# One ring of weight slots from the last token projection on, and three more slots: a hybrid attention / DeltaNet / gated-MLP block on eight cores

## The chip, the cores and the metric

One Trainium2 chip, eight cores, each running the same program on its own 64 tokens (512 tokens in all; a core computes keys, values and the recurrent state over its whole causal prefix, and everything behind the attention for its own 64 tokens and a halo of 2). No core waits for another, but all read the same weights from HBM. The metric is the device time of one execution in microseconds, which is that of the slowest core; lower is better.

## The reference

`x` is 512 x 2048 in float32. The layer is

```
mod  = silu(c) @ w_ada + b_ada                 # 2048 -> 12288: shifts, scales, gates
h    = rms_norm(x) * (1 + scale) + shift
proj = h @ w_in                                # 8 FoX heads, 8 gated DeltaNet heads
o_a  = forgetting attention (softmax with forget gates), RMS-normed per head
o_b  = gated delta rule over conv + silu q/k/v, RMS-normed, times silu(gate)
y    = concat(o_a, o_b) @ w_out                # 2048 x 2048
x1   = x + gate_m * rms_norm(y)
h2   = rms_norm(x1) * (1 + scale_f) + shift_f
u    = causal conv (width 3) of h2 @ w_up      # 2048 x 11264
y2   = (silu(u_gate) * u_val) @ w_down         # 5632 x 2048
out  = x1 + gate_f * rms_norm(y2)
```

## The kernel before

**Weights.** Every weight is read once per core, in loads of 1 MB (128 partitions x 2048 float32). A load lands in a slot in SBUF and is used in two halves, called parts, of 1024 columns. For each part ScalarE copies the landed data to `w_hi` (`hi`, line 1038), VectorE subtracts to get `w_lo` (`lo`, line 1503; for some parts of the channel mixer GpSimd does it, line 1491), and TensorE multiplies with `w_hi` and `w_lo`. There are `N_PART` = 4 buffers of `w_hi` and `w_lo`, so `hi` of part p waits until TensorE has used part p - 4 (semaphore `w_used`). A slot is free once both its parts have their `w_lo` (`lo_done`).

**Order of the work.** Each engine runs one written-out order of instructions. Behind the projections of `w_in` come, in this order and partly interleaved: the attention of the second four FoX heads, with the last token projection (FoX keys and values over all tokens) and the first parts of the output projection woven between its heads; the rest of the output projection; the gate rows (diagonal matrices in `diag`, multiplied by ones, lines 950 and 1962); the norm, residual and second norm (`x1`, `h2`); and the channel mixer. The output projection takes 16 loads of `w_out`, called w_out loads 0 to 15 here, in the order of `OUT_ORDER`; its 32 parts are 2 per load. Parts 0 to 7 stand in the attention's `between_last` (matmul lines 908 to 912), parts 8 to 10 ahead of the turning of the last attention output, parts 11 to 31 behind it. ScalarE evacuates each quarter of the output (`out_evac`, line 1314); the last evacuation stands behind the `hi` of parts 34 and 35, which belong to the second load of the channel mixer. The four squares and the `rsqrt` of the last attention output (lines 1266, 1042, 1043) stand behind the `hi` of parts 6 to 10.

The channel mixer has 132 loads of `w_up` and `w_down` (lines 994 to 996 and 1012, 1013 on TensorE). It is worked in blocks; each is gate, value, and then the down projection of the block before, with the convolution on VectorE.

**Slots and SyncE.** SyncE issues all weight loads, in one order, and waits ahead of each until its slot is free. `MIX_LOADS` (line 121) is the order up to the output projection; its last part runs over the three slots of `raw`. So w_out load n is issued when load n - 3 has its `w_lo`. Behind these come the loads of the channel mixer (lines 509 to 521): eight slots of their own, `raw_ffn`, which lie over the mixer's memory and so wait until TensorE has used the last part of the token projections (`w_used` at least `2 * W_OUT`), and the three slots of `raw`: 11 slots in a ring.

```
MIX_LOADS += [("w", n) for n in range(W_OUT, W_FFN)]
...
sp.wait_ge(S["w_used"], 2 * W_OUT)
for n in range(len(ffn_order)):
    wn = W_FFN + n
    if n >= N_RAW_FFN:
        for part in (2 * (wn - N_RAW_FFN), 2 * (wn - N_RAW_FFN) + 1):
            sp.wait_ge(*lo_done(part))
```

`x_own` (the core's own rows of x, loaded by GpSimd's queue at line 1485 and used at line 1981), `y_hi`/`y_lo` (the attention output, read by the output projection) and `y2` (which also holds `diag`) stand in this stage too; `x_own` and `y2` have 2048 columns each, `y_hi` and `y_lo` together 2112.

Of the kernel before, what the change touches and what calls it, by code (L numbers as in the profile page):

```python
# [14 lines left out]
F32 = mybir.dt.float32  # L15
F32R = mybir.dt.float32r
ACT = mybir.ActivationFunctionType
# [6 lines left out]
OWN = T // CORES  # L24
# [4 lines left out]
KB = D // P  # L29
# [48 lines left out]
W_OUT = W_START[-1]  # L78
W_FFN = W_OUT + 16
# [4 lines left out]
N_W = W_FFN + 12 * NG  # L84
# [5 lines left out]
N_ADA0 = 8 * N_FIRST  # L90
# [5 lines left out]
def behind(i):  # L96

    return [("ada", n) for n in range(ADA_UPTO[i] - ADA_BEHIND[i], ADA_UPTO[i])]
# [9 lines left out]
MIX_LOADS = []  # L108
# [9 lines left out]
        N_KV_SLOT_END = MIX_LOADS.index(("w", _t + 4))  # L118
for _i in range(1, 16):
    MIX_LOADS += [("w", W_START[U_FOX] + _i)] + behind(16 + _i)  # L120
MIX_LOADS += [("w", n) for n in range(W_OUT, W_FFN)]
N_RAW, N_RAW_OWN, N_PART = 3, 8, 4
N_EARLY, N_KV_SLOT = 4, 4
N_RAW_FFN = N_RAW_OWN + N_RAW
MIX_AT = {x: i for i, x in enumerate(MIX_LOADS)}

A_PARTS = [(0, 0), (0, 1), (1, 0), (2, 0), (2, 1), (1, 1), (3, 0), (3, 1), (4, 0), (5, 0), (5, 1), (4, 1)]
# [5 lines left out]
def part_of(part):  # L133

    return A_PARTS[part] if part < 2 * N_A else (part // 2, part % 2)
# [8 lines left out]
MIX_SLOT = []  # L144
# [14 lines left out]
def parts_end(wn):  # L159

    return A_PARTS.index((wn, 1)) + 1 if wn < N_A else 2 * wn + 2


def conv_at(kind, h):

    if h >= 4:
        return 2 * h + (kind == "v")
    return h if kind == "k" else 4 + h


def ada_full(n):
# [33 lines left out]
def build(nc, I, consts, tmask, out):  # L205
# [5 lines left out]
    with ctx:  # L211
        def sb(name, cols, dt=F32, where=None):
            return (where or ctx).enter_context(nc.sbuf_tensor(name, [P, cols], dt))
# [7 lines left out]
        st = sb("st", 48)  # L221
        raw = sb("raw", N_RAW * 2048)
# [31 lines left out]

        ffm = ExitStack()
        raw_ffn = sb("raw_ffn", N_RAW_OWN * 2048, F32, ffm)
        y_hi = sb("y_hi", KB * NT, F32R, ffm)
        y_lo = sb("y_lo", KB * NT, F32R, ffm)
        x_own = sb("x_own", D, F32, ffm)
        x1 = sb("x1", D, F32, ffm)  # L260
        gm_row = sb("gm_row", D, F32, ffm)
# [8 lines left out]
        y2 = sb("y2", D, F32, ffm)  # L270
# [6 lines left out]
        G = [ctx.enter_context(nc.psum_tensor(f"G{b}", [P, T], F32)) for b in range(5)]  # L277
# [28 lines left out]
        def cs(c, n=P):  # L306
# [2 lines left out]
        ident, ones, eps, one = cs(C_ID), cs(C_ONE), cs(C_EPS, 1), cs(C_EPS + 1, 1)  # L309

        names = """cst_in rows_in1 rows_in2 small_in own_in fab_in fab_stored
            raw0 raw1 raw2 raw3 raw4 raw5 raw6 raw7 raw8 raw9 raw10 rawf0 rawf1 rawf2 rawf3 rawf4 rawf5 rawf6 rawf7 rawf8 rawf9 rawf10
            hi_ready lo_ready lo_pool w_used ada_step ada_sum_done ada_taken
            x_in0 x_in1 x_in2 x_in3 cleared vec_t vec_ready cond_ready x_scaled xt_done xn_ready
            mod_ready h_scaled h_shifted h_hi_done h_ready
# [14 lines left out]
        rawf_in = [S[f"rawf{b}"] for b in range(N_RAW_FFN)]  # L330
        crow_in = [S[f"crow{b}"] for b in range(4)]

        def xs(tile, k, a=0, b=T):
# [9 lines left out]

            return kvb[g][:, (2 * h + j) * T + a:(2 * h + j) * T + b]

        def ffn_slot(slot):

            return (raw_ffn, slot) if slot < N_RAW_OWN else (raw, slot - N_RAW_OWN)

        def mix_place(at):  # L350

            slot = MIX_SLOT[at]
            if slot < N_RAW:
                return raw[:, slot * 2048:(slot + 1) * 2048]
            slot -= N_RAW
            if slot < N_EARLY:
                return raw_early[:, slot * 2048:(slot + 1) * 2048]
            slot -= N_EARLY
            return kvb[slot // 2][:, (slot % 2) * 2048:(slot % 2 + 1) * 2048]

        def mix_landed(at):

            dmas = [2 if m < ("ada", N_ADA0) and m[0] == "ada" else 1 for m in MIX_LOADS]
            return raw_in[MIX_SLOT[at]], 16 * sum(dmas[a] for a in range(at + 1) if MIX_SLOT[a] == MIX_SLOT[at])

        def ffn_place(wn):

            at = wn - W_FFN
            tile, slot = ffn_slot(at % N_RAW_FFN)
            return tile[:, slot * 2048:(slot + 1) * 2048]  # L370

        def landed(wn):

            if wn < W_FFN:
                return mix_landed(MIX_AT["w", wn])
            at = wn - W_FFN
            return rawf_in[at % N_RAW_FFN], 16 * (at // N_RAW_FFN + 1)

        def src_of(part):

            wn, half = part_of(part)
            place = mix_place(MIX_AT["w", wn]) if wn < W_FFN else ffn_place(wn)
            return place[:, half * 1024:(half + 1) * 1024]

        def acc_free(u):
# [51 lines left out]
        ffn_order = []  # L437
# [9 lines left out]
        def ffn_load(wn):  # L447
            return ffn_order[wn - W_FFN]
# [21 lines left out]
        @block.sync  # L470
        def _(sp):
            def mix_load(at):

                kind, n = MIX_LOADS[at]
                if MIX_SLOT[at] in MIX_SLOT[:at]:
                    before, m = MIX_LOADS[max(a for a in range(at) if MIX_SLOT[a] == MIX_SLOT[at])]
                    if before == "ada":
                        sp.wait_ge(S["ada_step"], 2 * m + 2)
                    else:
                        sp.wait_ge(S["lo_ready"], parts_end(m))  # L480
                elif MIX_SLOT[at] >= N_RAW + N_EARLY:
                    sp.wait_ge(S["xt_done"], 16)
                if kind == "ada":
                    a, b = ADA_GROUPS[n // 8]
                    rows = w_ada[n % 8 * 256:(n % 8 + 1) * 256, :]
                    dst = mix_place(at).rearrange("p (k s c) -> p k s c", k=2, s=2)
                    src = rows.rearrange("(k p) (s c) -> p k s c", p=P, c=512)[:, :, a:b + 1:b - a, :]
                    if b - a > 1:
                        for k in range(2):
                            sp.dma_start(dst[:, k], src[:, k]).then_inc(mix_landed(at)[0], 16)  # L490
                        return
                    src = rows[:, a * 512:(b + 1) * 512]
                    dst = mix_place(at).rearrange("p (k c) -> p k c", k=2)
# [12 lines left out]
            for at in range(len(MIX_LOADS)):  # L506
                mix_load(at)

            sp.wait_ge(S["w_used"], 2 * W_OUT)
            for n in range(len(ffn_order)):  # L510
                wn = W_FFN + n
                if n >= N_RAW_FFN:
                    for part in (2 * (wn - N_RAW_FFN), 2 * (wn - N_RAW_FFN) + 1):
                        sp.wait_ge(*lo_done(part))
                elif n >= N_RAW_OWN:

                    last = max(at for at in range(len(MIX_LOADS)) if MIX_SLOT[at] == n - N_RAW_OWN)
                    sp.wait_ge(S["lo_ready"], 2 * (MIX_LOADS[last][1] + 1))
                src, blocks = w_of(wn)
                sp.dma_start(ffn_place(wn).rearrange("p (k c) -> p k c", k=blocks),  # L520
                             src.rearrange("(k p) c -> p k c", p=P)).then_inc(landed(wn)[0], 16)
# [507 lines left out]
        def _(act):  # L1029
            A = nc.scalar.activation  # L1030
# [289 lines left out]
            for p in range(12, 36):  # L1320
                hi(2 * W_OUT + p)
                k = p - 20
# [17 lines left out]
            for k4 in range(4):  # L1340
                c = slice(4 * k4 * NT, 4 * (k4 + 1) * NT)
# [26 lines left out]
            for wn in range(W_FFN, N_W):  # L1368
                kind, p, q = ffn_load(wn)
                for half in range(2):  # L1370
                    part = 2 * wn + half
                    if part - 2 * W_FFN >= 4:
                        hi(part)
                    at = 2 * q + half
# [23 lines left out]
                A(y2[:, q * 512:(q + 1) * 512], G[q][:, :], ACT.Copy).then_inc(S["y2_evac"], 1)  # L1398
            for q in range(4):
                act.wait_ge(S["fold_done"], q + 1)  # L1400
                A(x_own[0:OWN, q * 512:(q + 1) * 512], G[q][0:OWN, :], ACT.Square, accum_out=st[0:OWN, 36 + q:37 + q])\
                    .then_inc(S["y2_ss"], 1)
            act.wait_ge(S["y2_sum"], 1)
            rsqrt(st[0:OWN, 41:42], st[0:OWN, 40:41], 1.0 / D).then_inc(S["r3_ready"], 1)
# [759 lines left out]
```

## Time and profile before

| | us |
|---|---|
| median of three runs (lowest, highest) | 1363.42 (1359.93, 1367.52) |
| the profiled execution | 1359.37 |
| its span on the slowest core, core 1 | 1357.5 |
| spans of the eight cores | 1335.8 to 1357.5 |
| TensorE busy on core 1, share of the span | 1129.5 (83%) |
| VectorE | 1043.4 (77%) |
| ScalarE | 680.4 (50%) |
| GpSimd | 227.7 (17%) |
| moved by DMA | 326.82 MB, 241 GB/s in the mean |

The profile is one execution on one core, with times from the span's start. A busy share is a mean over stages with different limits, so the stage must be looked at for itself: a view by windows gives busy time, the granted clock of TensorE (1.00 is 2.4 GHz, 0.50 is 1.2 GHz) and what the transfers moved in each. The lists of waits say for whom an engine sat idle. A timeline row gives start, duration, engine, source line, output and inputs, and in brackets the idle time before it and what ended that. A row with several instructions (x2) covers them all. An issue of SyncE is the time at which a transfer enters the queue, not its landing.

### The profile page before, as it was taken

The page shows a single profiled execution, that of the slowest core. Times are in us where ns is not written, and L with a number is a line of the kernel's source. Part 1 is how long each engine was busy: PE and PEld are TensorE (multiplying, and loading weights), DVE is VectorE, ACT ScalarE, POOL GpSimd, SP SyncE. Part 2 cuts the span into 40 slices and gives each one's busy share as a digit, 9 for nine tenths or more (in the row PEclk, how much of TensorE's full clock was granted, in tenths as well). Part 3 has the DMA queues.
Part 4 walks back from the last instruction along what each step waited for, and adds up shares of the span by engine and source line. Part 5 has one row for each costly group of instructions (what it writes and reads, how often), then busy time and mean ns, then how long its engine had stood idle before and what let it go on. Part 6 is the DMA issues. An engine that isn't in the chain of part 4 may idle for free. (4 is left out here: it accounts for less than half of the span.)

```text
span 1357.5 us, 14611 instructions; the slowest of 8 cores (1335.8 to 1357.5 us)
## 1 busy us (share of the span) xinstructions
PE 1129.5 (83%) x5438; PEld 838.7 (62%) x5438; DVE 1043.4 (77%) x1323; ACT 680.4 (50%) x864; POOL 227.7 (17%) x154
## 2 busy tenths in 40 slices
PE   0467669798999888899888977896998989797976
PEld 0356557687777777787776766655555555555553
DVE  0678859867785765767847667587899998989897
ACT  4512236545536353422223123566776767676766
POOL 2011110031331213224201000000022212222210
PEclk9587779899999998899989888986998999999989
DMA  9898842836455465556468886689999999999992
GB/s 242 243 295 281 291 124 93 234 123 206 144 194 172 139 194 163 186 158 194 161 209 246 276 284 215 185 273 319 327 337 329 339 329 338 333 338 331 328 350 106
DMA packets 149254, 326.82 MB, mean 241 GB/s; under 512 B 6098, under 2 KB 61570, under 8 KB 142974
## 3 DMA queue, kind: packets, MB, share of 16 engines
q1 hardware_dynamic: 146560, 316.06, 71.4%
q0 software_dynamic: 2016, 5.60, 2.2%
q10 hardware_dynamic: 608, 4.23, 0.9%
q8 instruction: 43, 0.70, 0.2%
q14 instruction: 27, 0.22, 0.1%
HBM read 325.31 MB, written 0.56 MB: 240 GB/s over the span
## 5 line engine op out<-in xcount | busy, mean ns | idle before, releaser
L1038 ACT ACTIVATE w_hi<-raw 128x1024 fp32r<-128x1024 f32 x202 | 208.3, 1054 | 176.7 <-DMA raw<-w_in 123.7
L1503 DVE TENSOR_TENSOR w_lo<-raw,w_hi 128x1024 fp32r<-128x1024 f32 x194 | 247.1, 1291 | 44.6 <-ACT w_hi L1038 44.0
L1503 DVE TENSOR_TENSOR w_lo<-raw_ffn,w_hi 128x1024 fp32r<-128x1024 f32 x170 | 237.6, 1421 | 21.3 <-ACT w_hi L1038 20.3
L1038 ACT ACTIVATE w_hi<-raw_ffn 128x1024 fp32r<-128x1024 f32 x192 | 199.9, 1057 | 76.5 <-PE acc L996 28.2
L554 PE MATMUL acc<-x_hi,w_hi 128*128 128x512 f32 x416 | 175.2, 421 | 11.2 <-DVE w_lo L1503 9.6
L556 PE MATMUL acc<-x_lo,w_hi 128*128 128x512 f32 x416 | 175.1, 421 | 0.0
L558 PE MATMUL acc<-x_hi,w_lo 128*128 128x512 f32 x416 | 172.5, 415 | 0.0
L1543 DVE SCALAR_TENSOR_TENSOR ada_one<-raw,cond,ada_one 128x1024 f32<-128x1024 f32 x97 | 130.1, 1341 | 26.0 <-DMA raw<-w_ada 23.3
L1012 PE MATMUL G<-w_hi,hid 128*128 128x512 f32 x176 | 80.8, 459 | 27.9 <-DVE w_lo L1503 27.2
L1463 POOL TENSOR_TENSOR work<-work,cst 128x512 f32<-128x512 f32 x48 | 75.1, 1572 | 169.8 <-PE G L584 110.1
L554 PEld LDWEIGHTS acc<-x_hi,w_hi 128*128 128x128 f32 x416 | 82.6, 199 | 30.7 <-issue 13.5
L558 PEld LDWEIGHTS acc<-x_hi,w_lo 128*128 128x128 f32 x416 | 83.0, 199 | 15.4
L1491 POOL TENSOR_TENSOR w_lo<-raw_ffn,w_hi 128x1024 fp32r<-128x1024 f32 x22 | 55.7, 2531 | 218.4 <-ACT w_hi L1038 218.4
L556 PEld LDWEIGHTS acc<-x_lo,w_hi 128*128 128x128 f32 x416 | 82.9, 199 | 14.4 <-issue 0.5
L994 PE MATMUL acc<-w_hi,h_hi 128*66 128x512 f32 x176 | 71.4, 406 | 11.5 <-DVE w_lo L1503 8.8
L1013 PE MATMUL G<-w_lo,hid 128*128 128x512 f32 x176 | 75.5, 429 | 0.0
L1188 ACT ACTIVATE work<-G 128x512 f32<-128x512 f32 x40 | 23.8, 595 | 102.5 <-PE G L535 102.5
L584 PE MATMUL G<-work 128*128 128x128 f32 x432 | 60.9, 287 | 14.5 <-POOL work L1471 12.1
L1806 DVE TENSOR_TENSOR work<-work,G 128x256 f32<-128x256 f32 x40 | 16.8, 419 | 73.0 <-PE G L792 72.9
L995 PE MATMUL acc<-w_lo,h_hi 128*66 128x512 f32 x176 | 70.7, 402 | 0.0
L996 PE MATMUL acc<-w_hi,h_lo 128*66 128x512 f32 x176 | 70.3, 399 | 0.0
L1012 PEld LDWEIGHTS G<-w_hi,hid 128*128 128x128 f32 x176 | 36.9, 210 | 54.0 <-DVE w_lo L1503 43.5
(364 smaller groups left out, 2200.5 us busy)
## 6 DMA issues: line engine op xcount, KB each, us to landing
raw_ffn<-w_up SPq DMA_DIRECT2D x63, 1024.0 KB, 16.7
raw<-w_ada SPq DMA_DIRECT2D x62, 1024.0 KB, 6.4
raw<-w_in SPq DMA_DIRECT2D x49, 1024.0 KB, 6.6
raw_ffn<-w_down SPq DMA_DIRECT2D x33, 1024.0 KB, 16.1
raw<-w_up SPq DMA_DIRECT2D x25, 1024.0 KB, 14.3
kv<-w_ada SPq DMA_DIRECT2D x32, 512.0 KB, 10.9
raw<-w_out SPq DMA_DIRECT2D x16, 1024.0 KB, 7.0
raw<-w_ada SPq DMA_DIRECT2D x24, 512.0 KB, 11.8
```

The costliest lines, as they stand in the source:

```text
L554: mm(acc[u % 2][:, :], hi[:, c], xs(x_hi, k), start=k == 0, stop=False)
L556: mm(acc[u % 2][:, :], hi[:, c], xs(x_lo, k), start=False, stop=False)
L558: last = mm(acc[u % 2][:, :], lo[:, c], xs(x_hi, k), start=False, stop=k == KB - 1)
L994: mm(dst, xt(h2_hi, k), hi, start=k == 0, stop=False)
L995: mm(dst, xt(h2_hi, k), lo, start=False, stop=False)
L996: last = mm(dst, xt(h2_lo, k), hi, start=False, stop=k == KB - 1)
L1012: mm(G[q][:, :], lhs, part_at(w_hi, part)[:, c], start=p == 0 and kk == 0, stop=False)
L1013: last = mm(G[q][:, :], lhs, part_at(w_lo, part)[:, c], start=False, stop=p == NB - 1 and kk == 4 * n - 1)
L1038: A(part_at(w_hi, part), src_of(part), ACT.Copy).then_inc(S["hi_ready"], 1)
L1463: TT(heads(Upb[l % 2]), heads(Up_t), over_heads(cs(C_MU + P * (l + 1))), ALU.mult).then_inc(S["upb_ready"], 1)
L1503: TT(part_at(w_lo, part), src_of(part), part_at(w_hi, part).bitcast(F32), ALU.subtract)\
L1543: ins = STT(total, src, cond[:, k:k + 1], total, ALU.mult, ALU.add)
```

## The change

The first three w_out loads stay in the three slots of `raw`, as before. From the fourth on, w_out loads and channel mixer loads share one ring (`RING_SLOT`, one entry for each of the 13 + 132 loads). The wait for the last token projection now stands ahead of w_out load 3 and not ahead of the first channel mixer load. The ring starts with 11 slots: eight of `raw_ffn`, then the three of `raw`. At places 24, 25 and 26 (`R_MORE` = 24) of the ring three more slots of one load each are opened: `raw_y`, which lies over `y_hi`/`y_lo`, after TensorE has used the last w_out part; `y2`, after the products of both sets of gate rows have read its diagonals (`grow_done` at `2 * KB`); `x_own`, after `x1` has been made. From then on a slot comes round every 14 loads. The last square of the kernel (line 1401) writes its unneeded output to `gm_row` instead of `x_own`. Semaphores of the slots are shared between the stages. Nothing that is computed changes.

```diff
-MIX_LOADS += [("w", n) for n in range(W_OUT, W_FFN)]
+MIX_LOADS += [("w", n) for n in range(W_OUT, W_OUT + 3)]
+W_RING = W_OUT + 3
 N_RAW, N_RAW_OWN, N_PART = 3, 8, 4
 N_EARLY, N_KV_SLOT = 4, 4
-N_RAW_FFN = N_RAW_OWN + N_RAW
+N_RING = N_RAW_OWN + N_RAW
+N_MORE = 3
+R_MORE = 2 * N_RING + 2
...
+def ring_before(r):
+
+    if r < R_MORE:
+        return r - N_RING
+    return r - N_RING - N_MORE if r >= R_MORE + N_MORE else -1
+
+def ring_slot(r):
+
+    while ring_before(r) >= 0:
+        r = ring_before(r)
+    return r if r < N_RING else N_RING + r - R_MORE
+
+RING_SLOT = [ring_slot(r) for r in range(N_W - W_RING)]
...
+        y_place = ExitStack()
+        raw_y = sb("raw_y", 2048, F32, y_place)
+        y_place.close()
         y_hi = sb("y_hi", KB * NT, F32R, ffm)
...
+        def ring_tile(slot):
+
+            if slot < N_RAW_OWN:
+                return raw_ffn[:, slot * 2048:(slot + 1) * 2048]
+            if slot < N_RING:
+                return raw[:, (slot - N_RAW_OWN) * 2048:(slot - N_RAW_OWN + 1) * 2048]
+            return (raw_y, y2, x_own)[slot - N_RING][:, :]
...
             sp.wait_ge(S["w_used"], 2 * W_OUT)
-            for n in range(len(ffn_order)):
-                wn = W_FFN + n
-                if n >= N_RAW_FFN:
-                    for part in (2 * (wn - N_RAW_FFN), 2 * (wn - N_RAW_FFN) + 1):
+            for r, slot in enumerate(RING_SLOT):
+                wn = W_RING + r
+                before = ring_before(r)
+                if before >= 0:
+                    for part in (2 * (W_RING + before), 2 * (W_RING + before) + 1):
                         sp.wait_ge(*lo_done(part))
-                elif n >= N_RAW_OWN:
-
-                    last = max(at for at in range(len(MIX_LOADS)) if MIX_SLOT[at] == n - N_RAW_OWN)
+                elif r >= N_RAW_OWN and slot < N_RING:
+
+                    last = max(at for at in range(len(MIX_LOADS)) if MIX_SLOT[at] == slot - N_RAW_OWN)
                     sp.wait_ge(S["lo_ready"], 2 * (MIX_LOADS[last][1] + 1))
+                elif slot == N_RING:
+                    sp.wait_ge(S["w_used"], 2 * W_FFN)
+                elif slot == N_RING + 1:
+                    sp.wait_ge(S["grow_done"], 2 * KB)
+                elif slot == N_RING + 2:
+                    sp.wait_ge(S["x1_ready"], 4)
...
-                A(x_own[0:OWN, q * 512:(q + 1) * 512], G[q][0:OWN, :], ACT.Square, accum_out=st[0:OWN, 36 + q:37 + q])\
+                A(gm_row[0:OWN, q * 512:(q + 1) * 512], G[q][0:OWN, :], ACT.Square, accum_out=st[0:OWN, 36 + q:37 + q])\
```

## Rows read from the trace of the kernel before

**Rows 1.** Spans and mean granted clock of two of the cores.

```profile
core 0: 1345.2 us, clock 0.939
core 1: 1357.5 us, clock 0.918
```

**Rows 2.** The page: GB/s of core 1 in 40 slices of its span.

```profile
GB/s 242 243 295 281 291 124 93 234 123 206 144 194 172 139 194 163 186 158 194 161 209 246 276 284 215 185 273 319 327 337 329 339 329 338 333 338 331 328 350 106
```

**Rows 3.** Core 1 by windows: busy time, granted clock, DMA share, GB/s.

```profile
856.00:865.00 9.00, 7.56 (x49) 5.50 (x47) 3.46 (x8) 3.98 (x7) 0.00 (x0) 1.00 0.00 0
890.00:915.00 25.00, 24.61 (x123) 15.47 (x121) 20.32 (x38) 17.33 (x26) 0.00 (x0) 1.00 0.85 276
915.00:920.00 5.00, 3.10 (x9) 1.55 (x8) 3.96 (x4) 3.93 (x4) 0.00 (x0) 0.75 1.00 316
935.00:945.00 10.00, 7.50 (x34) 7.34 (x35) 5.12 (x20) 3.56 (x8) 0.00 (x0) 0.50 1.00 315
947.00:1344.00 397.00, 357.13 (x1492) 217.66 (x1491) 372.64 (x506) 287.16 (x298) 75.59 (x30) 0.96 0.96 325
```

**Rows 4.** ScalarE's waits for transfers, 780 to 990 us: total, times, longest.

```profile
ACT w_hi L1038 <- DMA raw<-w_out: 12.5, 9, 2.3
...
ACT w_hi L1038 <- DMA raw_ffn<-w_up: 2.2, 2, 1.4
```

**Rows 5.** Largest waits of ScalarE and TensorE, 947 to 1344 us.

```profile
ACT w_hi L1038 <- PE acc L996: 40.1, 73, 2.6
...
PE G L1012 <- DVE w_lo L1503: 27.2, 22, 2.6
```

**Rows 6.** Line 520's loads issued in 956 to 1000 and 1250 to 1300.

```profile
DMA to landing us min/median/max: 11.2/12.4/13.7
...
DMA to landing us min/median/max: 22.2/23.8/25.6
```

**Rows 7.** TensorE in order of time: start, duration, idle time before, releaser.

```profile
856.24 0.39 PE L558 MATMUL acc<-x_hi,w_lo 128*128 128x512 f32 x1
...
884.84 0.69 PE L908 MATMUL nb<-w_hi,y_hi 128*66 128x512 f32 x1 [1.48 <-DVE y_lo L1921]
...
917.28 0.56 PE L908 MATMUL acc<-w_hi,y_hi 128*66 128x512 f32 x1 [1.90 <-DVE w_lo L1503]
...
924.46 0.82 PE L950 MATMUL G<-y,cst 128*66 128x128 f32 x6
...
944.32 0.67 PE L994 MATMUL acc<-w_hi,h_hi 128*66 128x512 f32 x1
```

**Rows 8.** SyncE's issues in order of time: w_out, then first mixer loads.

```profile
841.07 69.86 SPq L498 DMA_DIRECT2D raw<-w_out  x16
910.98 19.34 SPq L520 DMA_DIRECT2D raw_ffn<-w_up  x8
```

**Rows 9.** ScalarE in order of time: loads 0, 3, 4, 5, 16, 17, evacuation.

```profile
847.32 2.01 ACT L1038 ACTIVATE w_hi<-raw 128x1024 fp32r<-128x1024 f32 x2 [1.69 <-DMA raw<-w_out]
...
869.00 2.00 ACT L1038 ACTIVATE w_hi<-raw 128x1024 fp32r<-128x1024 f32 x2
872.94 2.01 ACT L1038 ACTIVATE w_hi<-raw 128x1024 fp32r<-128x1024 f32 x2 [1.95 <-DMA raw<-w_out]
875.61 1.06 ACT L1038 ACTIVATE w_hi<-raw 128x1024 fp32r<-128x1024 f32 x1 [0.67 <-DMA raw<-w_out]
...
921.04 2.01 ACT L1038 ACTIVATE w_hi<-raw_ffn 128x1024 fp32r<-128x1024 f32 x2 [1.40 <-DMA raw_ffn<-w_up]
923.82 2.00 ACT L1038 ACTIVATE w_hi<-raw_ffn 128x1024 fp32r<-128x1024 f32 x2 [0.76 <-DMA raw_ffn<-w_up]
925.73 0.58 ACT L1317 ACTIVATE h<-acc 66x512 f32<-66x512 f32 x1
```

**Rows 10.** VectorE: its waits in 884.8 to 921.4 us, and x1.

```profile
DVE w_lo L1503 <- ACT w_hi L1038: 5.5, 3, 2.5
...
930.17 2.73 DVE L1981 SCALAR_TENSOR_TENSOR x<-x,st,x_own 66x512 f32<-66x512 f32 x4 [0.93 <-ACT st L1043]
```

More of the change, by code:

```diff
@@ L311, in build @@
         names = """cst_in rows_in1 rows_in2 small_in own_in fab_in fab_stored
-            raw0 raw1 raw2 raw3 raw4 raw5 raw6 raw7 raw8 raw9 raw10 rawf0 rawf1 rawf2 rawf3 rawf4 rawf5 rawf6 rawf7 rawf8 rawf9 rawf10
+            raw0 raw1 raw2 raw3 raw4 raw5 raw6 raw7 raw8 raw9 raw10 more0 more1 more2
             hi_ready lo_ready lo_pool w_used ada_step ada_sum_done ada_taken
@@ L329, in build @@
         raw_in = [S[f"raw{b}"] for b in range(N_RAW + N_EARLY + N_KV_SLOT)]
-        rawf_in = [S[f"rawf{b}"] for b in range(N_RAW_FFN)]
+        ring_in = raw_in[N_RAW:] + raw_in[:N_RAW] + [S[f"more{b}"] for b in range(N_MORE)]
         crow_in = [S[f"crow{b}"] for b in range(4)]
@@ L344, in kv_at @@
             return kvb[g][:, (2 * h + j) * T + a:(2 * h + j) * T + b]
-        def ffn_slot(slot):
-            return (raw_ffn, slot) if slot < N_RAW_OWN else (raw, slot - N_RAW_OWN)
+        def ring_tile(slot):
[4 more added lines that the diff above has]
+            return (raw_y, y2, x_own)[slot - N_RING][:, :]
         def mix_place(at):
@@ L359, in mix_place, with mix_dmas, ring_place @@
             return kvb[slot // 2][:, (slot % 2) * 2048:(slot % 2 + 1) * 2048]
+        def mix_dmas(slot, end):
+            dmas = [2 if m < ("ada", N_ADA0) and m[0] == "ada" else 1 for m in MIX_LOADS]
+            return sum(dmas[a] for a in range(end) if MIX_SLOT[a] == slot)
         def mix_landed(at):
[L363 to L370, printed above, removed]
+            return raw_in[MIX_SLOT[at]], 16 * mix_dmas(MIX_SLOT[at], at + 1)
+        def ring_place(wn):
+            return ring_tile(RING_SLOT[wn - W_RING])
         def landed(wn):
-            if wn < W_FFN:
+            if wn < W_RING:
                 return mix_landed(MIX_AT["w", wn])
-            at = wn - W_FFN
-            return rawf_in[at % N_RAW_FFN], 16 * (at // N_RAW_FFN + 1)
+            slot = RING_SLOT[wn - W_RING]
+            earlier = mix_dmas((slot + N_RAW) % N_RING, len(MIX_LOADS)) if slot < N_RING else 0
+            return ring_in[slot], 16 * (earlier + RING_SLOT[:wn - W_RING + 1].count(slot))
         def src_of(part):
             wn, half = part_of(part)
-            place = mix_place(MIX_AT["w", wn]) if wn < W_FFN else ffn_place(wn)
+            place = mix_place(MIX_AT["w", wn]) if wn < W_RING else ring_place(wn)
             return place[:, half * 1024:(half + 1) * 1024]
@@ L509, in _ @@
             sp.wait_ge(S["w_used"], 2 * W_OUT)
-            for n in range(len(ffn_order)):
-                wn = W_FFN + n
-                if n >= N_RAW_FFN:
-                    for part in (2 * (wn - N_RAW_FFN), 2 * (wn - N_RAW_FFN) + 1):
+            for r, slot in enumerate(RING_SLOT):
[3 more added lines that the diff above has]
+                    for part in (2 * (W_RING + before), 2 * (W_RING + before) + 1):
                         sp.wait_ge(*lo_done(part))
-                elif n >= N_RAW_OWN:
-                    last = max(at for at in range(len(MIX_LOADS)) if MIX_SLOT[at] == n - N_RAW_OWN)
+                elif r >= N_RAW_OWN and slot < N_RING:
+                    last = max(at for at in range(len(MIX_LOADS)) if MIX_SLOT[at] == slot - N_RAW_OWN)
                     sp.wait_ge(S["lo_ready"], 2 * (MIX_LOADS[last][1] + 1))
+                elif slot == N_RING:
[4 more added lines that the diff above has]
+                    sp.wait_ge(S["x1_ready"], 4)
                 src, blocks = w_of(wn)
-                sp.dma_start(ffn_place(wn).rearrange("p (k c) -> p k c", k=blocks),
+                sp.dma_start(ring_place(wn).rearrange("p (k c) -> p k c", k=blocks),
                              src.rearrange("(k p) c -> p k c", p=P)).then_inc(landed(wn)[0], 16)
```

## The prediction

> **What bounds the kernel now.** I read the cores first. The slowest, core 1, spans 1357.5 us, and its neighbour, core 0, is 12.3 us shorter [rows 1]. The profiled execution took 1359.37 us, 1.9 us more than that span; it lies 4 us under the median of 1363.42 us of the three runs. I work out a difference in core 1's trace and take it off the median.
>
> Then the slices and the stages. The transfers run near 330 GB/s only in the channel mixer. Before it they come in lumps: nothing moves in 856 to 865 us, 276 GB/s in 890 to 915 [rows 2, 3]. So 1.049 MB (one load) at 336 GB/s is 3.1 us, and idle room for about four loads lies between the last token projection and 880 us.
>
> Then the waits. From 780 to 990 us, ScalarE (ACT) waits 12.5 us in nine places for w_out loads and 2.2 us in two for the first channel mixer loads [rows 4]. From 947 us to the end of the mixer none of its waits names a transfer: its largest are TensorE (PE), and PE's is VectorE (DVE) [rows 5]. So the mixer is bound by the ring of compute over four split parts (w_hi, w_lo), with DVE busy 372.6 of 397 us [rows 3], though the transfers are just behind: the median time from issue to landing grows from 12.4 us (956 to 1000) to 23.8 us (1250 to 1300) [rows 6]. A load takes the mixer 397/130 = 3.05 us, so a slot comes round every 11 x 3.05 = 33.5 us. Take off some 4.5 us between its first w_hi and its last w_lo (two of each, at 1.06 and 1.2 us, with short waits): it is used 29 us after issue, and landed after at most 25.6. The lead is down to about 3 us near the end, and never gone.
>
> **The change, part by part.** *w_out loads 3 to 10* now wait for the last token projection part and then go out with no further wait; loads 0 to 2 are untouched. The last projection matmul ends at 856.6 [rows 7]. Before, 16 issues were spread over 69.9 us, each behind the w_lo of three loads earlier [rows 8]: load 3 went out at about 851, when load 0 had been split (its w_hi ends at 849.3 [rows 9]). A lone load takes 6.3 us from issue (841.07) to its w_hi (847.32) [rows 8, 9]. So afterwards load 3 lands at 862.9, load n at 862.9 + 3.1(n-3). Needed: load 3 at 869.0, load 4 at 871.0 (the end of the two before it), load 5 at 873.7 [rows 9]. They land at 862.9, 866.0 and 869.1: the later issue of load 3 costs nothing with 6 us of cover, and loads 4 and 5, which came late, do not any more. Load 15 is there at 900.1 (needed from 911), the first mixer loads, whose slots come free at about 882 and 886, at 903 and 906 (used at 921.0 and 923.8). Of the waits of rows 4 all from load 4 on go; only the 1.7 us of load 0 stays.
>
> What each is worth on the path:
> Term A, the attention's tail. On ACT the parts of loads 4 and 5 stand ahead of the squares and the rsqrt of the last attention output. They were held 1.95 and 0.67 us [rows 9]. Without that, part 10 is held instead by its buffer (PE ends part 6 at about 873.7): the squares start at 874.7, not 876.6. A = 1.9 us: PE's first matmul behind the attention moves from 884.84 to 882.9.
> Term B, the projection. PE runs from 884.84 to 924.62. In it: idle 1.90 us for a part whose load landed late [rows 7], 0.2 us of smaller gaps of that kind; and behind the 1.90 us gap the granted clock falls to 0.75 in 915 to 920 [rows 3], so that the last 24 matmuls take 7.18 us (917.28 to 924.46) where at full clock (0.232 us from one to the next) they take 5.57: 1.6 us. B = 3.7, and the projection then takes 36.1 us. Is DVE late next? In 884.8 to 921.4 it waited 5.5 us for w_hi [rows 10], so its own work is some 31 us, under PE's 36: it follows.
> Term C, the hand-over. The last evacuation stands on ACT behind the parts of the first two mixer loads, which waited for their landing (1.40 and 0.76 us) and so ended at 925.8, 1.1 us after PE [rows 9]. Afterwards only the last part's buffer holds it, again 1.0 to 1.2 us behind PE. C = 0; without the earlier landing of these loads, A and B would be lost here, as they would still have come at 921 and 923.8.
> From evacuation to mixer the chain (norm factors, x1, h2: 925.73 to 944.32, 18.6 us) has no transfer in it. Sum 1.9 + 3.7 = 5.6 us, so that core 1 would end after 1351.9 us.
>
> *Ring and slots in the mixer.* FFN load k lands some 18 to 20 us earlier than before, compute starts 5.6 us earlier: the lead grows by about 13 us and three more slots keep it from shrinking (14 x 3.05 instead of 11 x 3.05). Since nothing waited, that is worth 0 in this execution; upper end below. Stage length 397 us unchanged.
>
> *SyncE's new waits.* Loads in ring places 24, 25, 26 wait in order for PE's end of the projection (924.6 - 5.6 = 919), the second set of gate rows (about 922.5) and x1_ready (932.9 before [rows 10], 927 after). Queued behind the last: loads whose slots are already free. By then loads up to place 24 are issued, whose landing at 3.1 us each reaches to 937 or 940: 10 us of cover and a consumer 30 us away. Cost 0; if the queue ran dry, at most some 6 us of transfer time, still out of a lead of over 20.
>
> *Square into gm_row instead of x_own*: same instruction and shape, 0. *raw_y, more semaphores, place arithmetic*: nothing executed.
>
> *The neighbour.* Core 0 runs some 11 us ahead of core 1 at this point (its span is 12.3 us shorter [rows 1]), so its own eight-load burst starts near 846, when core 1's loads 0 to 2 are under way. Load 0 is nearly landed then (847.3 [rows 9]), and loads 1 and 2 are used only from 862.7 on. With all cores streaming core 1 still moves 327 to 350 GB/s [rows 2]; I cost it at 0.
> The Trainium skill (HBM Reference, Specifications (TRN2)) says that the two cores of a domain share its bandwidth, about 358 GB/s each when both stream and more for one alone, and that speaks against starting the burst earlier. By it load 0 could land up to 0.3 us later (an estimate from that page), and the sum would be 5.3 us. The slices of this trace, 327 to 350 GB/s for one core while all stream, agree with the share.
>
> **Rivals.**
> 1. *More gain, through the mixer's lead.* In a run a few us longer than the profiled one (the median is), transfers may be what makes it longer: at 1% slower transfers the last loads come 4 us later (1% of 130 x 3.1) and the 3 us of lead is gone. Then the new lead returns those us too. For: issue to landing grew by 11 us over the stage [rows 6]. Against: no wait names a transfer there. Price: 5.6 + 3 to 10; 1351 us.
> 2. *The clock keeps the gain.* PE's clock need not stay up: the stretch 935 to 945 is at 0.50, and 24 matmuls at 1.2 GHz instead of 2.4 cost 24 x 0.195 = 4.7 us. If a shifted idle stretch drops it once more, 1 us is left: 1362 us. Also here: the slowest core of a run being one that had fewer waits.
> 3. *Slower: the burst shares the transfers instead of passing them in order.* If eight loads at once progress together, load 3 lands not at 863 but with the batch, at 856.6 + 6.3 + 7 x 3.1 = 885: 16 us after it is needed at 869, and 10 us net (16 - 5.6): 1374 us at worst, about 1370 with partial sharing. It decides from load 3 landing later than about 875. Against: in the burst at 911, load after load was usable 2.8 us apart (921.04, 923.82), in order [rows 9]. It is the only place where the change delays a load.
> 4. *It does not do what it says*: issues blocked in SyncE's queue. In 911 to 930 eight issues took 19.3 us [rows 8]; the queue takes about five loads ahead. But a blocked issue means a full queue; worth 0 by itself.
>
> **Numbers.** Forecast (gain 3 to 8.5 us, 1355 to 1360.5): 0.60, at 1363.4 - 5.6 = 1357.8. Rival 1: 0.17. Rival 2 with 4: 0.14. Rival 3: 0.09. 0.5% is 6.8 us, about what a measurement here can tell from no change; so faster means under 1356.6. That is rival 1 and some 0.4 of the forecast's: 0.17 + 0.24 = 0.41; slower 0.09; the rest 0.50. Range 1350 (rival 1) to 1364 (rival 2's upper end, rival 3 left out).
>
> **What would show it.** ACT's waits for w_out and the first w_up shrink from 14.7 us to that of load 0 alone, 1.7 us. The first matmul behind the attention comes 2 us earlier relative to the last token projection, the end of the projection 5.5 to 6, the clock at its end is 1.00, DMA share near 1.00 from 860 on. The mixer stage keeps its length, with transfers waiting for slots: GB/s a little lower at its end. Wrong would be: a wait for load 3; PE waits on DVE in the projection that eat term B; a mixer stage whose length changes by more than 2 us.

## The result and the profile after

| | before | after |
|---|---|---|
| median of seven runs each, us | 1367.52 | 1354.72 |
| fastest | 1359.93 | 1350.26 |
| ratio, after to before (95% interval) | | 0.9936 (0.9912 to 0.9959) |
| profiled execution | 1359.37 | 1355.32 |
| its slowest core | core 1, 1357.5 | core 3, 1353.3 |

Faster by 0.64%, 8.7 us of the 1363.42 that the prediction started from; the interval runs from 5.6 to 12.0 us. Both medians hold disturbed runs, which the ratio leaves out. The same kernel run again, unedited (after_again), gave 0.9933 (0.9911 to 0.9956). What was expected there was 0.993 to 0.996, and a gain of the forecast's 5.6 us would be 0.996: it lies at the end of the first interval and just outside the second.

The stages of the eight cores, in us, worked out from the traces. The first three run from the end of the last token projection to the first matmul behind the attention, from there to the last of the output projection, and from there to the mixer's first matmul; then their sum, the mixer, and the lead (from landing to first use) of the mixer's third load and the smallest behind it:

| | core 1 before | all cores before | core 3 after | all cores after |
|---|---|---|---|---|
| attention's tail | 28.2 | 26.5 to 29.5 | 26.5 | 26.5 |
| projection | 39.8 | 37.0 to 39.8 | 35.2 | 35.2 to 35.3 |
| norms to mixer | 19.7 | 19.7 to 21.8 | 19.7 | 19.6 to 19.7 |
| sum | 87.7 | 84.9 to 88.8 | 81.4 | 81.3 to 81.4 |
| mixer | 399.6 | 397.8 to 400.3 | 400.9 | 399.3 to 400.9 |
| lead, third load | 19.8 | 19.8 to 20.8 | 23.3 | 23.3 to 29.1 |
| lead, smallest | 2.6 | 0.5 to 4.1 | 2.9 | 1.7 to 6.2 |

What stands ahead of the last token projection (837.8 to 856.6 us before, 846.0 to 857.5 after) the change doesn't touch; it differs by core and by execution, so stages are compared and not clock times. The mixer keeps its length. All of the gain lies in some 85 us between attention and mixer. The slowest spans of these two executions are only 4.2 us apart: 6.3 us less in the stretch, 0.9 us more ahead of it and 1.3 us more in the mixer.

Core 3 after, by the same windows, shifted by 1 us because its last token projection ended 0.9 us later, and the mixer by a window of its own (they answer [rows 3]). Columns: stretch and length; busy time of PE, PE's weight loads, DVE, ACT and POOL; granted clock, DMA share, GB/s:

```profile
857.00:866.00 9.00, 7.51 (x50) 5.46 (x48) 3.54 (x8) 4.07 (x7) 0.00 (x0) 1.00 0.80 238
891.00:916.00 25.00, 24.61 (x123) 15.53 (x122) 22.45 (x38) 20.61 (x29) 0.00 (x0) 1.00 0.99 317
916.00:921.00 5.00, 5.00 (x33) 3.68 (x31) 4.97 (x5) 3.90 (x6) 0.00 (x0) 1.00 1.02 317
941.00:1341.00 400.00, 361.46 (x1495) 219.19 (x1494) 372.23 (x507) 289.47 (x301) 77.59 (x30) 0.96 0.96 318
```

The stretch in which nothing moved now moves 238 GB/s, and the clock at the projection's end is 1.00 (0.75 before), with PE busy throughout. ACT's waits for transfers from 780 to 990 us, to be read against [rows 4]:

```profile
ACT w_hi L1075 <- DMA raw<-w_in: 9.3, 1, 9.3
ACT w_hi L1075 <- DMA raw<-w_out: 0.5, 1, 0.5
```

Of 14.7 us for w_out and the first mixer loads 0.5 is left, and that is load 0, which the change does not touch; the wait for `w_in` lies ahead of it. The rows behind it, in order of time: SyncE's issues, ACT and PE (they answer [rows 7 to 9]; line 1075 is the former 1038, 987 the former 950).

```profile
857.58 15.17 SPq L557 DMA_DIRECT2D raw_ffn<-w_out  x8
872.80 15.39 SPq L557 DMA_DIRECT2D raw<-w_out  x3
888.60 6.10 SPq L557 DMA_DIRECT2D raw_ffn<-w_out  x2
894.80 19.15 SPq L557 DMA_DIRECT2D raw_ffn<-w_up  x6
...
869.91 3.89 ACT L1075 ACTIVATE w_hi<-raw_ffn 128x1024 fp32r<-128x1024 f32 x4
874.78 1.06 ACT L1075 ACTIVATE w_hi<-raw_ffn 128x1024 fp32r<-128x1024 f32 x1 [0.98 <-PE acc L949]
...
917.97 1.06 ACT L1075 ACTIVATE w_hi<-raw_ffn 128x1024 fp32r<-128x1024 f32 x1 [0.34 <-PE acc L949]
919.36 1.06 ACT L1075 ACTIVATE w_hi<-raw_ffn 128x1024 fp32r<-128x1024 f32 x1 [0.33 <-PE acc L949]
920.32 0.57 ACT L1354 ACTIVATE h<-acc 66x512 f32<-66x512 f32 x1
...
884.01 0.44 PE L945 MATMUL nb<-w_hi,y_hi 128*66 128x512 f32 x1 [1.48 <-DVE y_lo L1958]
...
919.10 3.65 PE L987 MATMUL G<-y,cst 128*66 128x128 f32 x32
...
938.91 0.67 PE L1031 MATMUL acc<-w_hi,h_hi 128*66 128x512 f32 x1
```

The parts of loads 3 and 4 now follow one another (x4); load 5 waits for PE, that is for a buffer, and no longer for its landing. Each `hi` at the projection's end waits 0.33 us for PE, which is PE's own pace.

### The profile page after: what moved, and what is told of

Its sections match the earlier page's. It is cut to its first block and busy times, and to the rows that moved or that the text cites. A ratio compares the mean times of both kernels' runs of the same rounds, so it can differ in the third digit from the quotient of the medians.

```text
span 1353.3 us, 14621 instructions; the slowest of 8 cores (1340.3 to 1353.3 us)
## 1 busy us (share of the span) xinstructions
PE 1126.4 (83%) x5438; PEld 835.1 (62%) x5438; DVE 1041.5 (77%) x1323; ACT 681.7 (50%) x864; POOL 228.4 (17%) x154
## 5 line engine op out<-in xcount | busy, mean ns | idle before, releaser
L1075 ACT ACTIVATE w_hi<-raw 128x1024 fp32r<-128x1024 f32 x164 | 169.2, 1053 | 151.9 <-DMA raw<-w_in 125.7
L1540 DVE TENSOR_TENSOR w_lo<-raw,w_hi 128x1024 fp32r<-128x1024 f32 x160 | 205.7, 1300 | 40.7 <-ACT w_hi L1075 39.9
L1540 DVE TENSOR_TENSOR w_lo<-raw_ffn,w_hi 128x1024 fp32r<-128x1024 f32 x159 | 213.2, 1365 | 16.7 <-ACT w_hi L1075 15.7
L1075 ACT ACTIVATE w_hi<-raw_ffn 128x1024 fp32r<-128x1024 f32 x176 | 183.9, 1057 | 68.3 <-PE acc L1033 26.7
L1049 PE MATMUL G<-w_hi,hid 128*128 128x512 f32 x176 | 81.3, 462 | 26.7 <-DVE w_lo L1540 23.0
L591 PEld LDWEIGHTS acc<-x_hi,w_hi 128*128 128x128 f32 x416 | 81.9, 197 | 29.1 <-issue 13.4
L1528 POOL TENSOR_TENSOR w_lo<-raw_ffn,w_hi 128x1024 fp32r<-128x1024 f32 x17 | 43.4, 2555 | 241.3 <-ACT w_hi L1075 241.3
L621 PE MATMUL G<-work 128*128 128x128 f32 x432 | 58.0, 277 | 15.9 <-POOL work L1508 12.1
## 6 DMA issues: line engine op xcount, KB each, us to landing
raw<-w_up SPq DMA_DIRECT2D x20, 1024.0 KB, 21.8
raw<-w_ada SPq DMA_DIRECT2D x24, 512.0 KB, 11.2
```

Of the source, the lines that this page charges most:

```text
L591: mm(acc[u % 2][:, :], hi[:, c], xs(x_hi, k), start=k == 0, stop=False)
L1049: mm(G[q][:, :], lhs, part_at(w_hi, part)[:, c], start=p == 0 and kk == 0, stop=False)
L1075: A(part_at(w_hi, part), src_of(part), ACT.Copy).then_inc(S["hi_ready"], 1)
L1540: TT(part_at(w_lo, part), src_of(part), part_at(w_hi, part).bitcast(F32), ALU.subtract)\
```

## The experiments

"Stretch to the mixer" is the sum of the table, 84.9 to 88.8 us before and 81.4 after. Diffs are against the changed kernel unless something else is said.

### Which part of the change gains

**Without the three more slots (e_ring11).**

```diff
-N_MORE = 3
+N_MORE = 0
```

> The changed kernel without the three slots over y, the diagonals and own x: the ring keeps 11 slots. Theory (all of the gain lies between the last token projection and the mixer's first matmul, 85 to 89 us before and 81.4 after on every core; the slots buy nothing there): that stretch stays 81.4 us on every core, the mixer 399 to 401 us, the lead of the last mixer loads over their use 2 to 6 us as with 14 slots, since the transfers and not the slots set it; ratio to the kernel before 0.993 to 0.995, as the whole change (0.9936). Rival (the gain beyond the 5.6 us forecast comes from the three slots): the mixer is 2 to 4 us longer than with 14 slots, ratio 0.996 to 0.998.

Measured: ratio 0.9938 (0.9917 to 0.9959). Stretch to the mixer 81.3 to 81.4 us on all cores, mixer 399.3 to 400.0, smallest lead 1.1 to 3.3 us. The three slots are not where the gain is. They do leave the cores that are early more lead (5.3 to 6.2 us on cores 1, 2, 4 and 7 of the change, 1.1 to 3.3 here), which nothing uses.

**Only the three more slots (e_slots_only).** The ring begins at the first mixer load; w_out goes through three slots as in the kernel before.

```diff
-MIX_LOADS += [("w", n) for n in range(W_OUT, W_OUT + 3)]
-W_RING = W_OUT + 3
+MIX_LOADS += [("w", n) for n in range(W_OUT, W_FFN)]
+W_RING = W_FFN
...
-R_MORE = 2 * N_RING + 2
+R_MORE = N_RING
```

> Only the three more slots: w_out loads as in the kernel before (three slots, one behind the other), mixer loads from 14 slots instead of 11. Theory: nothing is gained. The stretch from the last token projection to the mixer stays 85 to 89 us with 8 to 12 us of ScalarE waits for w_out, the mixer 399 to 401, lead at the end 2 to 4 us; ratio 0.998 to 1.002. Rival (slots count): mixer 2 to 4 us shorter, ratio 0.997 or less.

Measured: 1.001 (0.9977 to 1.0044). The waits for w_out are back (780 to 990 us, core 0, the slowest):

```profile
ACT w_hi L1075 <- DMA raw<-w_out: 11.1, 7, 2.7
...
ACT w_hi L1075 <- DMA raw_ffn<-w_up: 3.3, 2, 2.0
```

Stretch 84.4 to 90.2 us, mixer 397.6 to 402.0. So the gain is the shared ring's alone. The lead, expected to stay at 2 to 4 us, was used up on all eight cores (0.0 to 0.1 us), and in the mixer ACT waited for transfers, 21.5 us in all on core 0 and not at all on core 6. Yet core 0's mixer took 399.2 us and core 6's 402.0: a wait that names a transfer is not yet a loss.

**w_out early, the mixer's stream not (e_w_out_early_only).**

```diff
+                if wn == W_FFN:
+                    for part in (2 * (W_OUT + 12), 2 * (W_OUT + 12) + 1):
+                        sp.wait_ge(*lo_done(part))
```

> The changed kernel, but the first mixer load waits until w_out load 12 has been split, which is when the kernel before could begin its mixer loads; so w_out is early and the mixer's stream is not. Theory (w_out waits are the gain, the mixer's lead is a budget used up to its last 2 to 6 us): last token projection to mixer 81.4 to 83 us, but the lead, which was 0.5 to 4 us in the kernel before, now starts 3 to 5 us lower against compute and is gone before the end: 1 to 4 us of transfer waits in the last third of the mixer, ratio 0.995 to 0.998. Rival (the mixer does not care for transfers): mixer 399 to 401 us without waits for transfers, ratio as the whole change, 0.9936.

Measured: 0.995 (0.993 to 0.9971). Stretch 81.3 to 83.5 us: the cores over 82 lose it between projection and mixer (21.2 to 21.8 instead of 19.7), at the two mixer loads ahead of the last evacuation. The lead starts at 20.4 to 21.2 us and comes down to 0.0 to 0.4 on all eight cores, and the mixer takes 399.0 to 400.5 us. ACT's waits for transfers in it came on five cores, 4.5 us on core 0 and 0.5 to 1.2 on cores 1, 4, 5 and 6, and cost nothing: core 0 has the shortest mixer. The theory had the lead and the waits about right, and their price wrong. That the first mixer loads go out early is worth up to 2 us on some cores at the hand-over, and the lead.

### What the lead is worth

**The stream late by design (e_late_stream).**

```diff
+                if wn == W_FFN + 2:
+                    sp.wait_ge(S["x1_ready"], 4)
```

> The changed kernel, but from the third mixer load on the loads wait for x1 (about 71 us behind the last token projection), so that the mixer starts with a lead of some 7 us instead of 23 to 29. Theory (a load takes the mixer 3.05 us and the transfers 3.15 to 3.2, so the mixer lives on its lead and loses it at 0.1 to 0.15 us a load): waits for transfers begin near the mixer's middle, the mixer is 8 to 13 us longer, 1362 to 1368 us. Rival (transfers slow down only because the slots hold them back, and run faster when compute waits): mixer at most 2 us longer, no more than 1357 us.

Measured: 1.0014 (0.999 to 1.0039), median 1366.04. The lead starts at 7.4 to 9.2 us and is first used up at load 61 to 86 of 148 (16 of w_out, 132 of the mixer); the mixer takes 408.8 to 411.9 us. ACT's waits in the mixer, core 5; the largest of ten for transfers, where the change has none:

```profile
ACT w_hi L1077 <- DMA raw_ffn<-w_up: 26.3, 23, 1.7
ACT w_hi L1077 <- DMA raw_ffn<-w_down: 18.9, 20, 2.3
ACT w_hi L1077 <- DMA raw<-w_up: 13.2, 11, 2.5
```

So transfers are the slower of the two all along the mixer (3.20 us a load between loads 40 and 130, against 3.05), and a lead of some 20 us at its start is just what 132 loads use up. A loss of 12 us of lead beyond that comes out nearly whole (10 us). The waits sum to over 70 us and cost 10: most took the place of waits for PE.

**Half the bytes (e_half_bytes).** 11 slots; each mixer load fetches half of its data, and compute works on what else the slot holds. All compute instructions stay.

```diff
+                if wn >= W_FFN and blocks > 1:
+                    dst, src = dst[:, 0:blocks // 2], src[:, 0:blocks // 2]
+                elif wn >= W_FFN:
+                    dst, src = dst[:, :, 0:1024], src[:, :, 0:1024]
```

> The ring of 11 slots, and every mixer load fetches only half of its data (part of the computation works on what the slot held before, so the output is not the reference's); all instructions of the compute engines are the same. Theory (the mixer's length is set by its compute, transfers run beside it at no cost): mixer 399 to 401 us as with whole loads, lead of over 20 us to the end, DMA share about half; ratio as e_ring11, 0.9938. Rival (transfers slow VectorE, ScalarE or TensorE down, or hold the compute back in places that no wait names): mixer 5 us shorter or more.

Measured: 0.9946 (0.9923 to 0.9969), mixer 399.1 to 400.2 us, smallest lead 20.6 to 21.1. Stretch 950 to 1300 us, the change first, then this kernel on its core 6:

```profile
950.00:1300.00 350.00, 318.37 (x1340) 191.67 (x1338) 328.87 (x453) 255.53 (x264) 72.81 (x28) 0.97 1.00 330
```

```profile
950.00:1300.00 350.00, 316.87 (x1353) 191.77 (x1352) 330.32 (x454) 255.99 (x266) 70.78 (x28) 0.98 0.58 173
```

173 instead of 330 GB/s changes nothing: 400 us is compute's own length, and the half of the transfers that was taken away had cost it nothing.

### A faster mixer, with and without the change

**All subtractions on DVE (e_no_pool).**

```diff
-            return 2 * W_FFN + 16 <= part < 2 * N_W - 8 and part % 2 == 1 and ffn_load(part // 2)[2] % 4 == 1
+            return False and part % 2 == 1 and ffn_load(part // 2)[2] % 4 == 1
```

> The changed kernel with all w_lo subtractions of the mixer on VectorE, none of the 30 on GpSimd. VectorE's subtractions there average 1.37 to 1.42 us with GpSimd at work and 1.22 where it is not, over some 230 of them 35 to 45 us; the 30 added cost 1.14 us each, 34 us. Theory: VectorE is relieved by 0 to 10 us, but the transfers leave only the 2 to 6 us of lead: mixer 394 to 401 us, first transfer waits near its end; ratio 0.990 to 0.996. Rival (VectorE's longer rows come from something other than GpSimd): VectorE has 34 us more to do, mixer 415 us or more, ratio over 1.004.

Measured: 0.9891 (0.9873 to 0.9909), median 1347.17: faster than both kernels, and a little more than expected. Mixer 390.9 to 394.3 us. DVE's subtractions from `raw_ffn` and `raw` in 945 to 1320 us, the change first, then this kernel on its core 1. Columns: name, shapes, count; busy us, mean ns of one; idle before and for whom:

```profile
L1540 DVE TENSOR_TENSOR w_lo<-raw_ffn,w_hi 128x1024 fp32r<-128x1024 f32 x122 | 169.7, 1410 | 10.7 <-ACT w_hi L1075 9.8
L1540 DVE TENSOR_TENSOR w_lo<-raw,w_hi 128x1024 fp32r<-128x1024 f32 x50 | 68.8, 1397 | 5.8 <-ACT w_hi L1075 5.5
```

```profile
L1540 DVE TENSOR_TENSOR w_lo<-raw_ffn,w_hi 128x1024 fp32r<-128x1024 f32 x143 | 171.6, 1217 | 11.6 <-ACT w_hi L1075 11.1
L1540 DVE TENSOR_TENSOR w_lo<-raw,w_hi 128x1024 fp32r<-128x1024 f32 x54 | 65.2, 1218 | 5.8 <-ACT w_hi L1075 5.5
```

1217 instead of 1410 ns in the mean: with GpSimd silent, DVE does 30 subtractions more and is done sooner. And now transfers bind, from load 100 to 111 on (core 1, in the mixer):

```profile
ACT w_hi L1075 <- DMA raw_ffn<-w_up: 13.8, 13, 1.7
ACT w_hi L1075 <- DMA raw_ffn<-w_down: 11.9, 13, 1.9
ACT w_hi L1075 <- DMA raw<-w_up: 7.0, 5, 1.6
```

**The same in the kernel before (e_before_no_pool).** The edit of e_no_pool alone.

> The kernel before (without the change), with all w_lo subtractions of the mixer on VectorE. With the change the same edit made the mixer 392 instead of 400 us, with the lead of the loads used up from load 101 to 113 on. Theory (the change's other half: its earlier stream pays for a faster mixer): here the lead starts at 20 us instead of 25 to 28 and was 0.5 to 4 us at the end, so transfers bind from about load 80 on and the mixer is 394.5 to 398 us; stretch to the mixer 85 to 89 as before; ratio 0.996 to 0.999. Rival (compute alone sets the mixer): 392 us as with the change, ratio 0.993 to 0.996.

Measured: 0.9938 (0.9902 to 0.9974), mixer 391.7 to 395.1 us (393.7 in the mean, against 392.5 with the change), stretch 84.8 to 89.5. The theory wanted 394.5 to 398. By ratio the two edits add: 0.9936 x 0.9938 = 0.9874, against 0.9891 (0.9873 to 0.9909) measured with both. But the two traces are of different chips, and their transfers ran at different paces: between loads 40 and 130 a load landed every 3.15 us here and every 3.20 us in e_no_pool. The change with the same edit on the chip and at the pace of this run is e_no_pool_ring11, below, with 11 slots as here: 389.9 us in the mean. So where transfers bind, the earlier stream is worth 3.8 us in the mixer, about half of what the theory wanted, and not the 1.2 us that the first comparison shows.

**And with half the bytes (e_no_pool_half_bytes).** The edits of e_no_pool and e_half_bytes.

> 11 slots, all subtractions on VectorE, and every mixer load fetches only half of its data (so the output is not the reference's). Theory (compute's own length once GpSimd is out; transfers cost the last 2 to 6 us of e_no_pool): mixer 386 to 390 us on all cores, no transfer waits; ratio 0.985 to 0.988. Rival (transfers did not bind in e_no_pool): 392 us.

Measured: 0.9809 (0.9745 to 0.9874), mixer 380.8 to 381.6 us on all cores, no wait for a transfer. Compute's own length without GpSimd is 381 us, 5 us below the lower end of what was expected; in e_no_pool the transfers hold it at 392.5. In the mixer DVE was busy for 366 us instead of the 375 of e_half_bytes and idle for 15 instead of 25: its pauses went too, which the sum of durations had not counted.

**And without the three slots (e_no_pool_ring11).** The edits of e_no_pool and e_ring11.

> The changed kernel with all subtractions on VectorE and without the three more slots. Now that transfers bind, a slot that is not free could cost. Theory (the stream is set by the transfers' pace from its start on; with 11 slots it is held back at the mixer's start, where the early cores have a lead of 28 us against 33.5 us of ring, by 1 to 3 us): mixer 392 to 395 us, ratio 0.989 to 0.992. Rival (the slots count for nothing here too): 392 us on average as e_no_pool, 0.989.

Measured: 0.9878 (0.9813 to 0.9942), mixer 388.7 to 392.2 us. This is below what either side expected. No loss from 11 slots shows even where transfers bind. That it is shorter by 2.5 us than e_no_pool with its 14 slots goes with the pace: 3.16 us a load instead of 3.20 is some 4 us over 90 loads.

### The hand-over

**The last evacuation one place earlier (e_evac_first).**

```diff
             for p in range(12, 36):
+                if p == 35:
+                    out_evac(3)
                 hi(2 * W_OUT + p)
...
-                if p - 3 in OUT_END:
+                if p - 3 in OUT_END[:3]:
```

> The changed kernel with the last evacuation of the output projection ahead of the w_hi of part 35 on ScalarE instead of behind it; both wait for the same last matmul. Theory (the hand-over is ScalarE's order now, no transfer): last token projection to mixer 80.4 instead of 81.4 us, mixer unchanged, ratio 0.992 to 0.995, not to be told from the change alone by time. Rival (the next on that path is something else, VectorE's copies or the gate rows): 81.2 us or more.

Measured: 0.9949 (0.9933 to 0.9965), stretch 81.3 us: nothing gained, the theory missed. DVE and ACT of its core 3:

```profile
921.95 0.59 ACT L1354 ACTIVATE h<-acc 66x512 f32<-66x512 f32 x1 [0.25 <-PE acc L949]
...
923.16 1.04 ACT L1075 ACTIVATE w_hi<-raw_ffn 128x1024 fp32r<-128x1024 f32 x1
```

```profile
924.23 1.23 DVE L1542 TENSOR_TENSOR w_lo<-raw_ffn,w_hi 128x1024 fp32r<-128x1024 f32 x1 [0.35 <-ACT w_hi L1075]
925.38 0.14 DVE L2012 TENSOR_REDUCE st<-st 66x1 f32<-66x4 f32 x1
```

The evacuation moved ahead of `hi` of part 35, but the next step, the sum on DVE, stands behind the `lo` of that same part, which now comes later. A wait moved from one engine's order into the next one's. Moving both wasn't tried.

## Why the prediction was right, and where it missed

**Where the gain is: right.** It forecast all of it between attention and mixer, nothing in the mixer, nothing from the slots. The stages, e_ring11 and e_slots_only show each of these.

**Load 3's later issue: right.** It landed ahead of its use by 6.6 us on core 3 after, 5.3 to 7.1 on all (cover of 6 was forecast). The burst lands in order: loads 3, 4 and 5 at 863.3, 866.9 and 870.5. Rival 3 is out. SyncE's new waits cost nothing, as forecast: on core 3 the loads for `raw_y`, `y2` and `x_own` were issued one behind the other, at 927.5, 929.5 and 931.1, with nothing to wait for.

**Term A: 1.9 forecast, 1.7 measured** (28.2 to 26.5 us).

**Term B: 3.7 forecast, 4.6 measured** on the slowest core (39.8 to 35.2); the others had 37.0 to 38.3 before. The idle and the clock behind it went as said; the projection ends at 35.2 us on every core, 0.9 under the 36.1 expected, because the first 30 matmuls took 8.6 us (884.01 to 892.56) and not 9.4: the granted clock in 885 to 890 was 0.71 (part of the stretch at 0.50, part at 1.00), before 0.50.

**Term C: 0 forecast, missed.** It was read from core 1 alone, where PE came so late that the evacuation followed it by 1.1 us. On the other seven cores the two mixer loads ahead of the evacuation held it longer. Core 3 before, whose last w_out matmul ended at 919.84:

```profile
917.82 2.01 ACT L1038 ACTIVATE w_hi<-raw_ffn 128x1024 fp32r<-128x1024 f32 x2 [1.53 <-DMA raw_ffn<-w_up]
921.13 2.01 ACT L1038 ACTIVATE w_hi<-raw_ffn 128x1024 fp32r<-128x1024 f32 x2 [1.30 <-DMA raw_ffn<-w_up]
923.04 0.58 ACT L1317 ACTIVATE h<-acc 66x512 f32<-66x512 f32 x1
```

3.2 us behind PE instead of 1.1: norms to mixer took 21.0 to 21.8 us on those seven, 19.7 on core 1 and 19.7 on all after. C is 1.3 to 2.1 us.

**The sum: right in sign and kind, short in size.** 5.6 us forecast; 6.3 in core 1's stages, 7.1 and 7.4 on cores 3 and 7, 3.5 to 5.4 on the others; 8.7 (5.6 to 12.0) in the times. That is above the 3 to 8.5 us which the forecast allowed itself and in the band that it gave to rival 1. Rival 1's mechanism was not at work (below), so that the number stands in that band is luck.

What the sum left out is the scatter among the cores. A run's time is that of its slowest core, and with w_out in three slots the stretch differs by 4 to 6 us among them. The cores that come to it late are the slowest of the run, and they also lose the most in it. In each of the twelve pairs of neighbours (0/1, 2/3, 4/5, 6/7) in the three traces with such a stretch (before, e_slots_only, e_before_no_pool), the core whose last token projection ended later took 1.6 to 4.2 us longer for it. The three slowest cores of before have 87.7 to 88.8 us, the four slowest of e_slots_only 88.0 to 90.2. After, all have 81.4: 6.3 to 8.8 us less on the core that counts. The runs that make up the 8.7 were not all traced, so this is argued from the traces that there are.

Transfers of w_out loads 4 to 15 in the trace of before, from issue to landing, core 0, then core 1 (min, median, max):

```profile
DMA to landing us min/median/max: 4.9/6.2/8.6
```

```profile
DMA to landing us min/median/max: 5.9/7.0/11.0
```

Cores 3 and 7 show 6.8 and 6.9, up to 11.2 and 11.8. With three slots in turn a longer landing easily becomes a wait. The forecast took core 1's loss for every core's and priced no scatter. Why the transfers take longer on the later core of a pair is not shown. Its neighbour's stream is the likely cause, but the traces do not tell when the cores started against one another, and no run isolated it.

**The mixer's lead: mis-sized.** Forecast: 13 us more, kept to the end. Measured: 3 to 9 us more at the third load (23.3 to 29.1 against 19.8 to 20.8), and a little over 1 us more at its smallest (4.2 against 2.9, means of the eight cores). Load 16 was to land 46.6 us behind the last token projection and landed 48.4 to 54.2 behind it.

The step that failed is "the neighbour", which the prediction cost at 0. In the trace of after, loads 3 to 7 land 2.7 to 3.0 us apart on the core of each pair whose last token projection ended earlier (388 to 350 GB/s) and 3.3 to 3.9 us apart on the later one, and load 16 comes 2.3 to 4.6 us later there. It cost no time, as the lead was long enough. In all ten traces with the early stream and all 40 pairs in them the later core's burst is the slower one. That fits a neighbour which has the transfers to itself until the other begins; it is argued, not isolated.

A smaller loss is in the windows of core 3 after:

```profile
862.00:874.00 12.00, 10.51 (x59) 7.06 (x58) 8.80 (x13) 9.88 (x13) 0.40 (x1) 1.00 1.01 314
...
878.00:887.00 9.00, 6.18 (x26) 3.44 (x25) 6.32 (x13) 7.52 (x13) 0.00 (x0) 0.86 1.03 255
887.00:900.00 13.00, 13.00 (x72) 8.99 (x71) 10.52 (x21) 8.36 (x11) 0.00 (x0) 0.97 1.02 354
```

From 878 to 887 the 0.5 MB of own x went over GpSimd's queue: 0.53 of the 2.30 MB moved, for 31.1% of the DMA engines' time, and load 8 landed 8.0 us behind load 7 (2.7 to 6.2 on the other cores).

The rest is pace: between loads 40 and 130 loads land 3.20 us apart after, and 3.16 before. The change does not do this. e_slots_only, whose stream starts as late as before, has 3.20 too, and e_no_pool_ring11, whose stream starts early, has 3.16. Every trace of whole loads from chips 13 and 15 has 3.19 to 3.20, and the two from chip 2 have 3.15 and 3.16 (the chip of the first two traces is not on record).

The Trainium skill (HBM Reference, Specifications (TRN2)), which the prediction weighed, has two cores share a domain at about 358 GB/s each, and more for one alone. Its share would give 2.9 us a load, an estimate from that page. The trace agrees in kind, with 2.7 to 3.0 us on the earlier cores; with both cores streaming the rows gave 3.15 to 3.20 in the mixer, which is 328 to 333 GB/s and somewhat less than the share.

**Rival 1** (the mixer short of transfers) is out: in e_slots_only, with w_out as before, the lead is used up without the mixer getting longer, and e_half_bytes moves nothing. It names the next bound, though: e_late_stream and e_no_pool run into it. **Rival 2**: the clock stayed up, 1.00 at the projection's end. **Rival 4**: SyncE was held by a full queue (eight issues in 15.2 us, three in 15.4) and it cost nothing.

## What to carry to other kernels

When all cores run one program side by side, read a stage with transfer waits on all of them: it scatters, the time is that of the slowest, and taking the waits away takes the scatter too.

A wait that names a landing is not yet a loss. In the stage behind the attention such waits were the whole gain. In the mixer of e_slots_only there were 21.5 us of them on one core at no cost, and in e_late_stream over 70 us that cost 10. So ask what the engine would have waited for next.

Three more slots for prefetching were worth nothing behind a lead that nothing used, and no gain of theirs showed where transfers bind either (e_no_pool beside e_no_pool_ring11). Moving the loads of the starved stage into the large ring gave the whole gain.

Before you move work to a second engine in order to relieve the first, look at the first one's durations while the second is at work, one by one and not only in the mean.

## What the hardware showed that I had not expected

In the mixer, 30 subtractions of 128 x 1024 ran on GpSimd beside 230 on DVE. 200 of the 230 took 1.2 us each and the other 30 took 2.1 to 3.4 us. On each of the eight cores every subtraction of GpSimd held one of DVE, which ended 1.08 to 1.09 us after GpSimd's did. One such pair on core 3 after:

```profile
1101.49 2.93 POOL L1528 TENSOR_TENSOR w_lo<-raw_y,w_hi 128x1024 fp32r<-128x1024 f32 x1 [8.24 <-ACT w_hi L1075]
1102.47 3.03 DVE L1540 TENSOR_TENSOR w_lo<-raw_y,w_hi 128x1024 fp32r<-128x1024 f32 x1
```

GpSimd's ended at 1104.42 and DVE's at 1105.50. The 30 held ones cost DVE some 44 us, more than the 37 that it was spared (30 x 1.22). Taking them back made the mixer 7 us shorter, or 18 us where transfers did not bind (399.6 to 381.2 us, both with half the bytes). The Trainium skill (GPSIMD Engine Reference, Specifications) says that the two engines share their SBUF interface, with contention where a DVE instruction has two SBUF inputs, as these have; the trace agrees, in that one of the two subtractions holds the other.

While 0.5 MB went over GpSimd's queue in the midst of SyncE's stream, all that core 3 moved fell from 314 to 255 GB/s for 9 us; behind it, it was 354.

Of two neighbours, the one whose last token projection ended later by its own clock got its burst of loads 3.3 to 3.9 us apart, the other 2.7 to 3.0 (the trace of after).

Halving the transfers (330 to 173 GB/s) changed no stage of compute by more than its scatter, 1 us.
